# A hybrid pooling and state-space block on eight cores: the pooled half of the output projection moved into the last quads

**Profile.** One profiled execution on the slowest core, in us unless ns is written; L12 is line 12 of the kernel. 1 busy time (PEld: TensorE's weight loads), 2 busy tenths in 40 slices (PEclk: granted clock), 3 DMA queues, 4 the chain that ended last, 5 costly groups with the idle time before them and its releaser, 6 DMA issues.

```text
span 826.4 us, 9951 instructions; the slowest of 8 cores (807.1 to 826.4 us)
## 1 busy us (share of the span) xinstructions
PE 651.3 (79%) x3752; PEld 436.6 (53%) x3752; DVE 503.2 (61%) x725; ACT 204.0 (25%) x403; POOL 248.6 (30%) x368
## 2 busy tenths in 40 slices
PE   2554368888988899999477648977956997979994
PEld 0020135555877787888344327954835894844441
DVE  6978485955523345444769995899899867000104
ACT  3570525354720101101011321111143122010011
POOL 1005754749597000000228114112933712000000
PEclk9995569999999999999797867789887768777998
DMA  8999787985336777767889999699796718644981
GB/s 230 323 203 278 232 262 244 310 262 189 105 82 185 211 204 202 209 209 190 192 191 253 249 254 236 126 290 270 194 206 143 187 33 253 236 139 133 310 313 51
DMA packets 83113, 173.37 MB, mean 210 GB/s; under 512 B 16213, under 2 KB 38357, under 8 KB 82169
## 3 DMA queue, kind: packets, MB, share of 16 engines
q1 hardware_dynamic: 53514, 139.49, 57.3%
q0 software_dynamic: 9936, 20.53, 11.7%
q10 hardware_dynamic: 19616, 12.73, 7.0%
HBM read 155.27 MB, written 13.24 MB: 204 GB/s over the span
## 4 chain that ended last, share of the span: by engine, by line
PE 40%; DMA 32%; POOL 11%; DVE 9%; SPq 4%; issue 2%; ACT 2%; ACTq 1%; DVEq 0%; POOLq 0%
DMA w<-in_w_z 9%; DMA gate_w<-in_ada_gate 7%; PE ps L634 6%; POOL hz L1477 5%; DMA pd_scr<-pdif 5%; PE ps L583 4%; DMA X<-u_scr 4%; DMA x_in<-in_xT 4%; PE ps L623 4%; DMA w<-in_w_pool 3%; PE ps L479 3%; PE ps L595 3%; PE ps L480 3%; PE ps L481 3%; POOL pdif L1480 3%; PE ps L648 3%
## 5 line engine op out<-in xcount | busy, mean ns | idle before, releaser
L479 PE MATMUL ps<-h,w_hi 128*128 128x512 f32 (+1 forms) x384 | 142.6, 371 | 9.4 <-DVE w_lo L1129 9.0
L480 PE MATMUL ps<-h,w_hi 128*128 128x512 f32 (+1 forms) x384 | 137.9, 359 | 0.0
L481 PE MATMUL ps<-h,w_lo 128*128 128x512 f32 (+1 forms) x384 | 137.0, 357 | 0.0
L583 PE MATMUL ps<-w,h_own 128*128 128x512 f32 x128 | 73.2, 725 | 38.3 <-DMA w<-in_w_z 38.3
L479 PEld LDWEIGHTS ps<-h,w_hi 128*128 128x128 f32 x384 | 73.1, 190 | 39.8 <-issue 22.1
L1545 POOL DMA_DIRECT2D PT<-p_scr x14 | 8.7, 621 | 276.8 <-DVEq L1297 276.2
L512 PE MATMUL ps<-ada_buf,cs 128*2 128x256 f32 x512 | 48.3, 478 | 41.6 <-DMA ada_buf<-in_ada_mod 35.8
L481 PEld LDWEIGHTS ps<-h,w_lo 128*128 128x128 f32 x384 | 72.8, 190 | 11.5
L480 PEld LDWEIGHTS ps<-h,w_hi 128*128 128x128 f32 x384 | 73.1, 190 | 10.3
L583 PEld LDWEIGHTS ps<-w,h_own 128*128 128x128 f32 x128 | 29.1, 239 | 72.8 <-DMA w<-in_w_z 41.6
L648 PE MATMUL ps<-X,E 128*128 128x160 f32 x256 | 44.8, 336 | 22.8 <-DMA X<-u_scr 21.3
(11 more groups left out here) (249 smaller groups left out, 1198.0 us busy)
## 6 DMA issues: line engine op xcount, KB each, us to landing
ada_buf<-in_ada_mod SPq DMA_DIRECT2D x64, 512.0 KB, 7.2
gate_w<-in_ada_gate SPq DMA_DIRECT2D x32, 512.0 KB, 5.7
w<-in_w_z SPq DMA_DIRECT2D x32, 512.0 KB, 12.7
w<-in_out_w SPq DMA_DIRECT2D x32, 512.0 KB, 12.5
x_in<-in_xT SPq DMA_DIRECT2D x8, 1280.0 KB, 19.2
w<-in_w_pool SPq DMA_DIRECT2D x16, 512.0 KB, 11.7
w<-in_glu_w SPq DMA_DIRECT2D x16, 512.0 KB, 6.8
PT<-p_scr POOLq DMA_DIRECT2D x14, 512.0 KB, 14.2
```

Of the source, the lines that this page charges most:

```text
L479: pe.matmul(dst, wh, ah, start=start, stop=False, skip_group_check=True)
L480: pe.matmul(dst, wh, al, start=False, stop=False, skip_group_check=True)
L481: return pe.matmul(dst, wl, ah, start=False, stop=stop, skip_group_check=True)
L583: mm = pe.matmul(ps[:, 7, :], h_own[k // 8][:, k % 8, :], w[:, NB * kk:NB * (kk + 1)], start=k == 0, stop=k == KT - 1)
```

**Timings so far.**

| | before |
|---|---|
| median of 3 runs | 833.95 us (823.7 to 836.4) |
| profiled execution, its own time | 828.23 us |
| profiled execution, span of its slowest core | 826.4 us |
| PE busy, share of the span | 651.3 us, 79% |
| DVE busy | 503.2 us, 61% |
| ACT busy | 204.0 us, 25% |
| POOL busy | 248.6 us, 30% |
| DMA moved, mean rate | 173.37 MB, 210 GB/s |

**Task.**

```python
h = _rmsnorm(x, norm_g) * (1.0 + scale[:, None]) + shift[:, None]
proj = h @ in_w                                   # 2048 -> 4096
u_pool, u_ssm, z = proj[..., :1024], proj[..., 1024:2048], proj[..., 2048:]
pool_out = _pool_mix(u_pool)                      # 2D box means minus token, per-group linear, scale
hs_f, hs_b = _s5_scan(u_ssm, ...)                 # 64 groups of 16 channels, 64 complex states, two ways
y = gelu(_s5_readout(hs_f, hs_b) + d_skip * u_ssm)
y1, y2 = jnp.split(y @ glu_w + glu_b, 2, axis=-1) # 1024 -> 2048
ssm_out = y1 * jax.nn.sigmoid(y2)
branch = jnp.concatenate([pool_out, ssm_out], axis=-1) * jax.nn.silu(z)
x = x + gate[:, None] * (branch @ out_w)          # 2048 -> 2048
return _rmsnorm(x, final_g)
```

**Modification.**

- The output projection is split by its rows. Rows 0 to 1023, those of the pooled half, become eight units `half_out`, two for each 512 output columns, done in quads 12 to 15 and accumulated in banks 6 and 7 of PSUM; ScalarE copies the sums to `part_out`. After the quads DVE multiplies it with the gate and adds it to `x_own`.
- The number of units in each quad is now a row of counts; the 27 old units are all done by quad 12.
- The gate is spread right after the quads, and no longer behind the GLU.
- The last readout is two passes: the 16 matmuls with `Mt` first, the 32 with `F` and `H` once `H` is there.
- The GLU's bias is laid into PSUM before the wait for `yT`.
- Lane 0 of the readout tables, a copy of the weights with a sign, is written by ScalarE; DVE computes the other eight of nine.
- After the quads 16 units are left: `glu` 0 to 7 and `out` 8 to 15.

```diff
+        UNITS += [("half_out", n, j) for n in range(4) for j in range(2)]
...
-        UNITS += [("out", k, 0) for k in range(7)] + [("glu", k, 0) for k in range(8)] + [("out", k, 0) for k in range(7, 16)]
+        UNITS += [("glu", k, 0) for k in range(8)] + [("out", k, 0) for k in range(8, KT)]
...
-        FILL_BEFORE = [min(FILL - 1, int(np.searchsorted(upto, upto[-1] * x / share[-1]))) for x in share]
-
-        FILL_BEFORE[NQ - 1], FILL_BEFORE[NQ] = FILL - 1, FILL
+        QUAD_UNITS = (1, 1, 2, 2, 3, 2, 3, 2, 3, 2, 3, 2, 3, 3, 2, 1)
+        FILL_BEFORE = [sum(QUAD_UNITS[:q]) for q in range(NQ + 1)]
...
+                    if kind == "half_out":
+                        src = a["out_w"][4 * j:4 * j + 4, :, NB * i:NB * (i + 1)].rearrange("k p c -> p k c")
+                        src = [src[:, 2 * h:2 * h + 2, :] for h in range(2)]
...
+                elif kind == "half_out":
+                    if i == 0 and j == 0:
+                        pe.wait_ge(sm("brT_ready"), 1)
+                    if i >= 2 and j == 0:
+                        pe.wait_ge(sm("half_out_ready"), i - 1)
+                    for kk in range(4):
+                        if kk == 2:
+                            middle(mm)
+                        k = 4 * j + kk
+                        mm = pe.matmul(ps[:, 6 + i % 2, :], brT[:, k, :], w[:, NB * kk:NB * (kk + 1)], start=k == 0, stop=k == 7)
...
+            def last_readout():
...
+                pe.wait_ge(sm("skipped"), b)
+                for i in range(GB):
+                    pe.matmul(ps[:, 5, OC * i:OC * (i + 1)], Mt[:, i, :], X[:, (QB * b + i // GQ) % XRING, i % GQ, NC - OC:NC],
+                              start=True, stop=False, skip_group_check=True)
+                pe.wait_ge(sm("hs_ready"), NBAT)
+                for i in range(GB):
+                    s, g = (QB * b + i // GQ) % FRING, i % GQ
+                    o = ps[:, 5, OC * i:OC * (i + 1)]
+                    pe.matmul(o, F[:, s, g, 0, SH:], H[:, i, 0, :], start=False, stop=False, skip_group_check=True)
+                    mm = pe.matmul(o, F[:, s, g, 1, SH:], H[:, i, 1, :], start=False, stop=True, skip_group_check=True)
...
-            for u in range(FILL, FILL + 4):
-                unit(u)
-            readout(NBAT - 1, 0, QB)
-            for u in range(FILL + 4, FILL + 7):
-                unit(u)
+            for n in range(4):
+                pe.wait_ge(sm("half_out_ready"), 4)
+                if n >= 2:
+                    pe.wait_ge(sm("gate_ready"), n - 1)
+                pe.matmul(ps[:, 6 + n % 2, :], ones[32 * n:32 * n + 1, :], gate_row[32 * n:32 * n + 1, :], start=True, stop=True) \
+                    .then_inc(sm("gate_spread"), 1)
+            last_readout()
             pe.wait_ge(sm("skipped"), NBAT)
-            for u in range(FILL + 7, FILL + 16):
+            for u in range(FILL, FILL + 8):
                 unit(u)
...
+            def first_lane(q):
...
+                for ri in range(2):
+                    e = act.activation(F[:, s, :, ri, 0:SH], cq[q % 4][:, :, ri, :], ACT.Copy, scale=(1.0, -1.0)[ri])
+                e.then_inc(sm("lane_ready"), 1)
...
+            dve.wait_ge(sm("gate_ready"), 4)
+            link(TT(part_out[:, :], part_out[:, :], gate_bc[:, :], ALU.mult))
+            dve.wait_ge(sm("end_loaded"), 32)
+            link(TT(x_own[:, :], x_own[:, :], part_out[:, :], ALU.add))
```

More of the change, by code:

```diff
@@ L217, in hybrid_block @@
         psc_bc = p3p("psc_bc", [128, PW])
+        part_out = nc.alloc_sbuf_tensor_at("part_out", [128, D], f32, offset=dif0)
+        gate_bc = nc.alloc_sbuf_tensor_at("gate_bc", [128, D], f32, offset=dif0 + 4 * D)
         w3 += [nc.alloc_sbuf_tensor_at(f"w3_{RING3 + s}", [128, D], f32, offset=LO + 4 * D * s) for s in range(END_RING - RING3)]
@@ L229, in hybrid_block @@
         x_own = p5("x_own", [128, D])
-        gate_bc = p5("gate_bc", [128, D])
         fg_bc = p5("fg_bc", [128, D])
@@ L261, in hybrid_block @@
             LOADS[u], HAD[u] = len(users), users[-1] if users else None
-        UNIT_COST = {"pool": 4, "pool_turn": 2, "pool_mix": 4, "z": 4.5, "branch_turn": 0}
-        upto = np.cumsum([0] + [UNIT_COST[x[0]] for x in UNITS[:FILL]])
-        share = np.cumsum([0] + [(1.6, 0.75, 0.75, 1)[q % QB] if q >= QB else 1 for q in range(NQ - 1)] + [0])
-        FILL_BEFORE = [min(FILL - 1, int(np.searchsorted(upto, upto[-1] * x / share[-1]))) for x in share]
-        FILL_BEFORE[NQ - 1], FILL_BEFORE[NQ] = FILL - 1, FILL
+        QUAD_UNITS = (1, 1, 2, 2, 3, 2, 3, 2, 3, 2, 3, 2, 3, 3, 2, 1)
+        FILL_BEFORE = [sum(QUAD_UNITS[:q]) for q in range(NQ + 1)]
+        assert FILL_BEFORE[NQ] == FILL
         GATE_Q = 3
@@ L381, in unit_load @@
                         sp.wait_ge(sm("bz_ready"), NQ)
-                    src = {"z": lambda: a["w_z"][i, j], "pool": lambda: a["w_pool"][i, j],
-                           "glu": lambda: a["glu_w"][i], "out": lambda: a["out_w"][i]}[kind]()
-                    sp.dma_start(w3[s][:, 0:D // 2], src[:, 0:D // 2]).then_inc(sm(f"half_loaded{s}"), 16)
+                    if kind == "half_out":
+                        src = a["out_w"][4 * j:4 * j + 4, :, NB * i:NB * (i + 1)].rearrange("k p c -> p k c")
+                        src = [src[:, 2 * h:2 * h + 2, :] for h in range(2)]
+                        dst = [w3[s][:, D // 2 * h:D // 2 * (h + 1)].rearrange("p (k c) -> p k c", k=2) for h in range(2)]
+                    else:
+                        src = {"z": lambda: a["w_z"][i, j], "pool": lambda: a["w_pool"][i, j],
+                               "glu": lambda: a["glu_w"][i], "out": lambda: a["out_w"][i]}[kind]()
+                        src, dst = ([x[:, D // 2 * h:D // 2 * (h + 1)] for h in range(2)] for x in (src, w3[s]))
+                    sp.dma_start(dst[0], src[0]).then_inc(sm(f"half_loaded{s}"), 16)
                     if HAD[u] is not None:
                         sp.wait_ge(sm("unit_used"), HAD[u] + 1)
-                    sp.dma_start(w3[s][:, D // 2:], src[:, D // 2:]).then_inc(sm(f"unit_loaded{s}"), 16)
+                    sp.dma_start(dst[1], src[1]).then_inc(sm(f"unit_loaded{s}"), 16)
                 if u == AT["pool", 0, 0] - 2:
@@ L404, in unit_load @@
                     sp.dma_start(psc_bc[:, :], a["pool_scale"].to_broadcast([128, PW])).then_inc(sm("psc_loaded"), 16)
-                if u == FILL + 9:
-                    sp.wait_ge(sm("y_evicted"), NBAT)
+                if u == FILL + END_RING - 1:
+                    sp.wait_ge(sm("quad_read"), NQ)
                     sp.dma_start(glub[:, :], a["glu_b"]).then_inc(sm("glub_loaded"), 16)
@@ L411, in unit_load @@
                     sp.dma_start(yT_in[:, :, :], y_scr.rearrange("(k p) t c -> p k (t c)", p=128)).then_inc(sm("y_loaded"), 16)
-                if u == FILL + 14:
+                if u == FILL + END_RING + 1:
                     sp.dma_start(x_own[:, :], a["x_own"]).then_inc(sm("end_loaded"), 16)
@@ L612, in unit @@
                     mm = turn(zs, 0)
+                elif kind == "half_out":
[8 more added lines that the diff above has]
+                        mm = pe.matmul(ps[:, 6 + i % 2, :], brT[:, k, :], w[:, NB * kk:NB * (kk + 1)], start=k == 0, stop=k == 7)
                 elif kind == "glu":
                     if i == 0:
-                        pe.wait_ge(sm("yT_ready"), 1)
+                        pe.wait_ge(sm("gate_ready"), 4)
                         pe.wait_ge(sm("glub_loaded"), 16)
@@ L619, in unit @@
                             pe.matmul(ps[:, 4 + n, :], ones[0:1, :], glub[0:1, NB * n:NB * (n + 1)], start=True, stop=False)
+                        pe.wait_ge(sm("yT_ready"), 1)
                     for n in range(4):
@@ L624, in unit @@
                 else:
-                    if i == 0:
-                        pe.wait_ge(sm("brT_ready"), 1)
+                    if i == 8:
                         pe.wait_ge(sm("s_read"), NQ)
                         pe.wait_ge(sm("own_copied"), NQ)
-                    if i == 8:
                         pe.wait_ge(sm("brT_ready"), 2)
@@ L633, in unit @@
                             middle(mm)
-                        mm = pe.matmul(ps[:, n, :], brT[:, i, :], w[:, NB * n:NB * (n + 1)], start=i == 0, stop=False)
+                        mm = pe.matmul(ps[:, n, :], brT[:, i, :], w[:, NB * n:NB * (n + 1)], start=i == 8, stop=False)
                 mm.then_inc(sm("unit_used"), 1)
@@ L656, in strips @@
                 pe.wait_ge(sm("f_ready"), q + 1)
+                pe.wait_ge(sm("lane_ready"), q + 1)
                 pe.wait_ge(sm("bz_ready"), q + 1)
@@ L684, in readout @@
                         mm.then_inc(sm("quad_read"), 1)
+            def last_readout():
+                b = NBAT - 1
+                for s in range(2):
+                    pe.wait_ge(sm(f"m_loaded{s}"), 16 * L * QB // 2 * NBAT)
+                pe.wait_ge(sm("skipped"), b)
[8 more added lines that the diff above has]
```

(43 more changed lines are left out.)

**After the run.** Run time went up by 2.5%.

The changed kernel took 848.71 us (median of 4 runs, 844.63 to 854.19) against 832.36 us on the same chip: ratio 1.025, 95% interval 1.0195 to 1.0306. It is slower by 2.5%, clear of the noise; the interval just leaves open whether the loss is over 2%. Some executions of a kernel fall into a slower state, and the ratios leave these out, so a ratio need not be the quotient of the medians beside it. The profiled execution's slowest core was core 0, with a span of 850.3 us, against 826.4 us before.

A forecast was written before the change was run, and what follows sets the result against it. The prediction took transfers to bound the quads up to 692 us and PE's own order after that. From 828 us it took 24 us off the end and added 12 us for the quads: 816 us, range 802 to 832.

The forecast's parts named there:

- The change takes these units out; the readout would end near 711; the GLU starts 23 us earlier; the end saves about 24 us.: Behind the quads: seven output units ahead of readout and GLU go; readout ends near 711, not 726.7; about 24 us saved.
- The eighth output unit hides sigmoid and product.: Behind the quads: the eighth output unit hides sigmoid and product, so its removal gives nothing.
- The quads grow by 8 to 20 us, likeliest 12.: In the quads: 8 more units, 8.4 MB and about 27 us of PE, mostly in the last four, cost 8 to 20 us.
- The rival, units that wait for their own transfers, near 855 us.: In the quads: two ring slots make added units wait, 7 us each, 56 in all; slower by over 2% had chance 0.09.

**Why the prediction was wrong.**

The prediction was 816 us, as 828 - 24 + 12; the kernel took 848.71 us against 832.36, a ratio of 1.025 (1.0195 to 1.0306). On the mean of the cores the two terms measured -5.2 for the end and +19.7 for the quads.

The main cause of the loss: PE work worth eight units of the output projection, 1 MB of weights and four 512-column matmuls each, was moved from a place where it filled waits into quads where PE had hardly a gap, and where it costs its PE time. Between quad 5 and the last, PE's busy time rose by 28.4 us and the stretch by 32.0 us (176.0 to 208.0). Only 7.2 us of this lie in quads 12 to 14, where the new units stand. The other 24.8 us lie in quads 5 to 11, into which five old units with weights were pushed to make room. Quads 5, 6 and 10, in which PE had been idle for 0.3 us in all, took five units more and grew by 17.0 us, 3.4 us each, which is what four such matmuls take at the full clock.

What the runs show of it:

- With the added matmuls cut to 64 columns and their loads kept, the kernel took 834.91 us, 0.998 (0.9934 to 1.0023) of the kernel before, so no loss was left beyond the noise.
- With their loads cut to 1/64 and the matmuls kept it took 849.39 us, and the last quad began at 700.1 us as in the changed kernel (699.8).
- With four of the new units taken out of quads 13 and 14 the quads shrank by 12.6 us, 3.2 us each.
- With the old units back in the quads where they had been and all eight new ones behind the quads, the last quad began at 682.3 us (680.1 in the old kernel), so the growth of the quads hangs on where the units stand.
- Behind the quads, in the old kernel, six output units narrowed to 64 columns, 14.9 us of PE time less, changed nothing: 0.999 (0.9905 to 1.0076), and the GLU began 62.1 us behind the last quad's first product instead of 62.3.

That PE time is also most of what the old units cost in quads 5 to 11 is read from the trace and not tested: PE's busy time rose there by 19.5 us of the 24.8. Its idle time rose by 5.3 us, and more of it is now a wait for weights (13.3 us, 1.9 before).

Step by step:

- **"The change takes these units out; the readout would end near 711; the GLU starts 23 us earlier; the end saves about 24 us."** This is the step that failed most. Four units stood in the wait for DVE's scan (14.5 us) and for the last taps, three in the round trip of y through device memory (14.0 us from the readout's end to the GLU after the change). Without them the readout started 3.6 us sooner (18.8 instead of 22.4 us behind the last quad's first product) and ended at the same 39.4 us. The end as a whole saved 5.2 us. The prediction took the old readout to start at 711.01 us and to last 15.7; it started at 708.48, as soon as the fourth output unit was done, and lasted 18.2. It let the readout's state half start as soon as H, the scan's result, was there; in fact the first pass had to wait for the taps, whose last transfer lands 18.7 us behind the last quad's first product (H is there at 14.5), and both passes ran at a granted clock of 0.50, where the old readout had begun at the full clock. The GLU did start 8.9 us sooner, but for another reason: the bias matmuls, 7.2 us, now run inside the round trip. That part of the sum was right. The rest is a round trip that is itself some 2 us shorter (13.9 us from the readout's end until yT is laid, 16.1 before); why was not tested.
- **What was taken for granted behind it, the same 30 us of GLU and 28 us of output units.** They took 31.3 and 31.2 us, 4.3 us more, at a lower clock: 0.89 on the mean in the output units instead of 1.00. With the six units narrowed in the old kernel the same happened, 31.3 us at 0.89, which points to PE's emptier time ahead of them. The Trainium skill, "TensorE: Matmul & The Clock Gate", in its part on the HAM clock gate, says that "the default state is throttled, and activity releases the throttle"; these traces agree, with 0.50 in the round trip that has PE half empty and 0.75 with the out units in it. The readout's small matmuls, though, kept PE busy for 20.63 of 21 us and ran at 0.50 all the same.
- **"The eighth output unit hides sigmoid and product."** Right: from the GLU's end to the next output unit it was 6.8 us before and 6.2 after.
- **"The quads grow by 8 to 20 us, likeliest 12."** The mean growth is 19.7 us, at the edge. It is made of two parts that the prediction had not sized apart: -12.2 us in quads 0 to 4, which hold one unit fewer, and +32.0 us from quad 5 on. The prediction put the cost mostly in the last four quads; 24.8 us of it came in quads 5 to 11, where it had counted ten idle microseconds of PE as room. The free DMA time (0.25 busy from 660 to 690 us) was real and worth nothing there, as PE was busy for 26.64 of those 30 us. The idle PE time in the quads, some 30 us before, did not shrink (34 us after): it lies in the quads whose length DVE's scan sets (7 and 11; 23.3 us before and 25.4 us after for quad 11) and in the ones right behind them. In the others PE has no gap.
- **The rival, units that wait for their own transfers, near 855 us.** Its time was close, though its own terms, 828 + 56 - 24, give 860 and not 855. Its mechanism is not what happened to the new units: their transfers could be taken out without any gain. For the old units pushed into quads 5 to 11 it stays open how much of the 5.3 us of idle time is theirs.
- **The slowest core.** The longest span grew by 23.9 us (826.4 to 850.3) while the mean grew by 14.4. Core 0 ran the GLU at a clock of 0.77 and the output units at 0.80, and took 70.0 us for them where core 4 took 59.5. Why two cores of eight got that clock stays open.

Giving the quads that end in a scan more units did not save it. The kernel took 849.63 us: the X load of quad 9 came late (8.1 us of wait instead of 1.1), and quads 0 to 4 took 8.1 us more with one unit more. The lane of the tables that ScalarE now writes took 4 us off DVE in quads 5 to 15, where mostly PE set the pace; its own worth was not measured.

**What to carry to other kernels.**

Before work is moved out of a tail, take its time out where it stands: here 14.9 us of PE work could be left out without any gain, as it filled waits for a scan and for a round trip through memory. And before it is moved into a stage, look at the engine that would do it, quad by quad and not on the average: idle DMA engines and a mean of 17% idle PE time said that there was room, while PE had next to no gap in most of the quads that took the units. Count the units that are pushed aside too: five old ones, moved to make room, stood in the quads that grew by 24.8 of the 32.0 us. The Trainium skill, "Perfetto Trace Analysis", under "Optimization Strategies", advises to work on the engines that hold up the critical path when TensorE stands idle. Here these are the scan, the taps and the round trip of y. The one part of the change that moved work into such a wait, the early bias, did bring its 7 us by the trace.

**What the runs showed of the hardware.**

With less work on TensorE its clock was lower. With 14.9 us of matmuls left out ahead of the GLU in the old kernel, the round trip's clock was 0.50 instead of 0.75, and the last 32 output matmuls took 31.3 instead of 28.1 us (0.89 instead of 1.00). With the added units narrowed in the quads, quads 12 to 14 ran at 0.54, 0.61 and 0.72 instead of 0.75, 0.96 and 0.76; the added matmuls took 18.4 us less there, and only 10.6 us came back. So an experiment that shortens matmuls can understate what their time costs, and matmuls that fill a wait can be worth something for the clock of what follows; whether they were worth it here was not tested by itself.

The transfers of the taps, which ScalarE sends off one by one within 5.3 us, need 6.7 us (the first) to 9.1 us (the last) to land on core 4 of the changed kernel. The readout waits for the last of them and not for the scan, which is done 4 us earlier.
